# RG-LRU gate products as pairs of 64-row matmuls, with keys, merge chunk and tail in another order

### What is the reference?

```python
h = rms_norm(x, pre_norm_w)
z = einsum('bsd,de->bse', h, w_in) + b_in        # 1024 tokens x 9232 columns
q, k, v, f_logit, gate_a, x_r, gate_r, mg_a, mg_r = split_columns(z)
y_a = forgetting_attention(q, k, v, log_sigmoid(f_logit)) * silu(gate_a) @ w_branch_a   # 16 heads of 64
xc = causal_depthwise_conv(x_r, conv_w, conv_b)                # 4 taps
xb = xc.reshape(bsz, seq, 16, 64)
r = sigmoid(einsum('bsgi,gij->bsgj', xb, rg_wa) + rg_ba)       # 16 blocks of 64x64
i = sigmoid(einsum('bsgi,gij->bsgj', xb, rg_wx) + rg_bx)
a = exp(-8 r softplus(-lam)); h_t = a h_(t-1) + sqrt(1 - a^2) (i xc)
y_r = (h_t * silu(gate_r)) @ w_branch_r
x = x + rms_norm((sigmoid(mg_a) * y_a + sigmoid(mg_r) * y_r) @ w_out, post_norm_w)
```

### What was edited?

Both gates' 64x64 weights of a block now stand side by side in 64 rows of one 128x128 tile (for the lower block in the opposite order). A gate step covers 512 tokens: for each of the three split products one matmul on rows 0 to 63 into the first bank and one on rows 64 to 127 into the second. Four sigmoids of 64x512 take the place of one of 128x1024. The chunk `("ma", 0)` moves from round 1 to round 4, between the two gate steps of tile 4, of which the first comes later than before. For the last channel tile ScalarE writes both copies of each key half, where a DMA made the second, and the last two heads' scores, probabilities and value products stand earlier among the branch products. GpSimd splits only two slabs; VectorE the rest. The split of the forget sums and its DMA stand earlier. VectorE's order in the tail follows TensorE's.

```diff
-FILL1 = {1: ("ma", 0), 2: ("ga", 1), 6: ("mr", 0)}
-FILL2 = {0: ("ga", 0), 1: ("gr", 1), 3: ("q", 1), 5: ("ma", 1)}
+FILL1 = {2: ("ga", 1), 6: ("mr", 0)}
+FILL2 = {0: ("ga", 0), 1: ("gr", 1), 3: ("q", 1), 4: ("ma", 0), 5: ("ma", 1)}
...
-        if i == 4:
-            jobs.append(("xr", 5, 1))
         if i in FILL1:
             jobs.append((*FILL1[i], 4))
         if i in FILL2:
             jobs.append((*FILL2[i], 4))
+        if i == 4:
+            jobs.append(("xr", 5, 1))
...
-POOL_LO = POOL_LO_START + [FIRST[job] for job in (("wr", 3), ("wr", 6), ("wa", 1), ("wa", 4))]
+POOL_LO = POOL_LO_START
...
                 def gate_weights(i):
-                    if i == 0:
-                        pool.wait_ge(s_zero, 5)
-                    else:
+                    if i:
                         pool.wait_ge(s_gwlo, i)
-                    for b in range(2):
-                        rows = slice(b * HD, (b + 1) * HD)
-                        pool.dma_start(gw_raw[rows, :, rows], gate_w[i, rows, :, :]).then_inc(s_gw, 16)
+                    pool.dma_start(gw_raw[:, :], gate_w[i]).then_inc(s_gw, 16)
...
-                    pool.wait_ge(s_i, j + 1)
+                    pool.wait_ge(s_i, 4 * j + 4)
...
-                def gate_r_sigmoid(i):
-                    act.wait_ge(s_gp, 2 * i + 1)
-                    nc.scalar.activation(r_t, ps_s[:, :], ACT.Sigmoid, bias=par("ba", i)).then_inc(s_r, 1)
-
-                def gate_i_sigmoid(i):
-                    act.wait_ge(s_gp, 2 * i + 2)
-                    nc.scalar.activation(i_t[:, :], ps_s[:, :], ACT.Sigmoid, bias=par("bx", i)).then_inc(s_i, 1)
+                    act.wait_ge(s_gw, 16 * (i + 1))
+                    nc.scalar.activation(gw_hi[:, :], gw_raw[:, :], ACT.Copy).then_inc(s_gwhi, 1)
+
+                def gate_sigmoids(i, g):
+                    act.wait_ge(s_gp, 2 * i + g + 1)
+                    cols = slice(g * BANK, (g + 1) * BANK)
+                    for rows, of in ((ROWS_0, ps_s[ROWS_0, 0:BANK]), (ROWS_1, ps_s[ROWS_1, BANK:2 * BANK])):
+                        nc.scalar.activation(r_t[rows, cols], of, ACT.Sigmoid, bias=par("ba", i, rows)).then_inc(s_r, 1)
+                    for rows, at, of in ((ROWS_0, ROWS_1, ps_s[ROWS_1, 0:BANK]), (ROWS_1, ROWS_0, ps_s[ROWS_0, BANK:2 * BANK])):
+                        nc.scalar.activation(i_t[rows, cols], of, ACT.Sigmoid, bias=par("bx", i, at)).then_inc(s_i, 1)
...
-                    if i == 4:
-                        gate_r_sigmoid(4)
...
+                    if i == 4:
+                        gate_sigmoids(4, 0)
+                        hi_until(LAST[f2] + 4)
+                        merge_sigmoid(f2)
+                        after(f2)
                         gates_rest(4)
...
-                keys_hi(i)
+                finished(act, ("k", i))
+                act.wait_ge(s_s, 2 * i)
+                for h, rows, other in ((0, ROWS_0, ROWS_1), (1, ROWS_1, ROWS_0)):
+                    nc.scalar.activation(k_hi[rows, h, :], ps_b[rows, :], ACT.Identity, bias=par("k", i, rows)).then_inc(s_khi, 1)
+                    nc.scalar.activation(k_hi[other, h, :], ps_b[rows, :], ACT.Identity, bias=par("k", i, rows)).then_inc(s_kcopy, 1)
+                    if h == 0:
+                        hi_until(FIRST["wr", 4])
                 pv_half(b)
-                hi_until(FIRST["wr", 4])
-                hi_until(FIRST["wr", 5])
+                hi_until(FIRST["wr", 6])
...
                     i, h = divmod(u, 2)
                     if h == 0:
-                        pe.wait_ge(s_kdup, 32 * (i + 1))
+                        if i == CT - 1:
+                            pe.wait_ge(s_kcopy, 2)
+                        else:
...
-                        pe.wait_ge(s_i, i + 1 if i < 4 else min(i + 2, CT))
+                        pe.wait_ge(s_r, 4 * (i + 1 if i < 4 else min(i + 2, CT)))
+                        pe.wait_ge(s_i, 4 * (i + 1 if i < 4 else min(i + 2, CT)))
...
-                        pe.wait_ge(s_r, i + 1)
-                    for b in range(2):
-                        cols = slice(b * BANK, (b + 1) * BANK)
-                        for p, (w, z) in enumerate(((gw_hi, xc_hi), (gw_hi, xc_lo), (gw_lo, xc_hi))):
-                            last = mm(ps_s[:, cols], w[:, g, :], z[:, cols], start=(p == 0), stop=(p == 2))
+                        pe.wait_ge(s_r, 4 * i + 2)
+                        pe.wait_ge(s_i, 4 * i + 2)
+                    cols = slice(g * BANK, (g + 1) * BANK)
+                    for p, (w, z) in enumerate(((gw_hi, xc_hi), (gw_hi, xc_lo), (gw_lo, xc_hi))):
+                        for b, rows in enumerate((ROWS_0, ROWS_1)):
+                            last = mm(ps_s[:, b * BANK:(b + 1) * BANK], w[rows, :], z[rows, cols], start=(p == 0), stop=(p == 2))
...
-                    if i == 4:
-                        gates(4, 0)
                     tile_part("k", i, ps_b, KT // 2, KT)
                     pv(b)
                     if f1:
                         chunk(f1)
                     pe.wait_ge(s_plo, 2 * b + 2)
-                    if i == 1:
-                        gates(j, 0)
+                    if i == 4:
+                        gates(4, 0)
                         chunk(f2)
-                        gates(j, 1)
-                    elif i == 4:
                         gates(4, 1)
                         pe.wait_ge(s_osum, 2 * i)
                         tile_part("xr", 5, ps_a, 0, KT)
+                        bank_free(f2)
                         values(q, 0)
                         values(q, 1)
...
-                branch("wr", 0, 6, ps_a, ur_hi, gate_r)
+                branch("wr", 0, 4, ps_a, ur_hi, gate_r)
                 pe.wait_ge(s_osum, HEADS - 2)
                 scores(a)
-                branch("wr", 6, KT, ps_a, ur_hi, gate_r)
-                pe.wait_ge(s_klo, 2 * CT)
-                branch("wa", 0, 1, ps_b, ua_hi, gate_a)
+                branch("wr", 4, 7, ps_a, ur_hi, gate_r)
                 turn_probs(a)
                 scores(b)
-                branch("wa", 1, 3, ps_b, ua_hi, gate_a)
+                branch("wr", 7, KT, ps_a, ur_hi, gate_r)
+                pe.wait_ge(s_klo, 2 * CT)
+                branch("wa", 0, 2, ps_b, ua_hi, gate_a)
                 pv(a)
                 turn_probs(b)
-                branch("wa", 3, 5, ps_b, ua_hi, gate_a)
+                branch("wa", 2, 4, ps_b, ua_hi, gate_a)
                 pv(b)
-                branch("wa", 5, KT, ps_b, ua_hi, gate_a)
+                branch("wa", 4, KT, ps_b, ua_hi, gate_a)
...
-    rows += [one[n] for n in ("conv_b", "rg_ba", "rg_bx", "rg_lambda")]
+    rows += [one["conv_b"], one["rg_ba"], one["rg_bx"].reshape(CT, 2, HD)[:, ::-1].reshape(D), one["rg_lambda"]]
...
-    gate_w = np.ascontiguousarray(np.stack([one["rg_wa"], one["rg_wx"]], axis=2).reshape(CT, P, 2, HD))
+    pairs = np.stack([one["rg_wa"], one["rg_wx"]], axis=2).reshape(CT, 2, HD, 2, HD)
+    gate_w = np.ascontiguousarray(np.stack([pairs[:, 0], pairs[:, 1, :, ::-1]], axis=1).reshape(CT, P, P))
```

More of the change, by code:

```diff
@@ L44 @@
 R_PRM = {name: n for n, name in enumerate(PRM)}
+ROWS_0, ROWS_1 = slice(0, HD), slice(HD, P)
 TILES = [TT - 2, TT - 1] + list(range(TT - 2))
 PAIRS = TT // 2
-FILL1 = {1: ("ma", 0), 2: ("ga", 1), 6: ("mr", 0)}
-FILL2 = {0: ("ga", 0), 1: ("gr", 1), 3: ("q", 1), 5: ("ma", 1)}
+FILL1 = {2: ("ga", 1), 6: ("mr", 0)}
+FILL2 = {0: ("ga", 0), 1: ("gr", 1), 3: ("q", 1), 4: ("ma", 0), 5: ("ma", 1)}
 VALUES = {2: 1, 4: 2, 6: 3}
@@ L178, in build @@
         stage = sb("stage", [P, BANK])
-        gw_hi = sb("gw_hi", [P, 2, P], f32r)
-        gw_raw = sb("gw_raw", [P, 2, P])
-        gw_lo = sb("gw_lo", [P, 2, P], f32r)
+        gw_hi = sb("gw_hi", [P, P], f32r)
+        gw_raw = sb("gw_raw", [P, P])
+        gw_lo = sb("gw_lo", [P, P], f32r)
         half = sb("half", [P, 2 * P])
@@ L244, in build @@
             "r_ready", "i_ready", "tanh_ready", "sqrt_ready", "decay_ready", "i_times_x", "rg_step", "ur_ready"))
+        s_kcopy = sem("k_other_half_by_act")
         s_khi, s_klo, s_kdup, s_crow0, s_crow, s_qone = (sem(n) for n in (
@@ L359, in _ @@
                 pool.dma_start(bf[:, 0:1], bf_d).then_inc(s_bf_in, 16)
-                pool.wait_ge(s_zero, 5)
+                pool.wait_ge(s_zero, 4)
                 pool.dma_start(c_d[2], pad_mask.to_broadcast([HEADS, SEQ])).then_inc(s_c_out, 16)
@@ L407, in _ @@
                 nc.gpsimd.tensor_tensor(f_1, f_1, valid_b[0:HEADS, :], ALU.mult).then_inc(s_logf, 1)
+                keys_other_half(0)
                 pool.wait_ge(s_chi, 1)
                 pool.dma_start(c_d[0], f_hi.bitcast(f32)).then_inc(s_c_out, 16)
-                keys_other_half(0)
                 pool.wait_ge(s_clo, 1)
@@ L426, in _ @@
                 mask_rows(CT - 1)
[L427 to L430, removed]
             @block.scalar
@@ L565, in conv_first @@
                     act.wait_ge(s_xrz, i + 1)
-                    act.wait_ge(s_zero, 6)
+                    act.wait_ge(s_zero, 5)
```

(100 more changed lines are left out.)

### Where does the old version spend its time?

One profiled execution on the slowest core, in us unless ns is written; L12 is line 12 of the kernel. 1 busy time (PEld: TensorE's weight loads), 2 busy tenths in 40 slices (PEclk: granted clock), 3 DMA queues, 4 the chain that ended last, 5 costly groups with the idle time before them and its releaser, 6 DMA issues. The chain is left out here.

```text
span 528.4 us, 6367 instructions; the slowest of 8 cores (521.1 to 528.4 us)
## 1 busy us (share of the span) xinstructions
PE 466.0 (88%) x2460; PEld 393.4 (74%) x2460; DVE 349.6 (66%) x433; ACT 307.4 (58%) x380; POOL 89.4 (17%) x87
## 2 busy tenths in 40 slices
PE   4899998899499979999966899799799899985975
PEld 2799886678388879888745699588678788864854
DVE  4677598499639862757593481745669637777883
ACT  5474559739574867428843735526466584682841
POOL 1024030500040004000500401200050030232000
PEclk9999999999899999999986999989979999998889
DMA  8905449712831440216200210311610805869401
GB/s 214 315 2 127 140 112 260 202 42 89 190 125 43 109 131 6 83 40 175 95 18 6 79 42 1 84 42 49 190 47 14 227 1 160 281 186 331 160 0 41
DMA packets 17468, 58.87 MB, mean 111 GB/s; under 512 B 2749, under 2 KB 2749, under 8 KB 17438
## 3 DMA queue, kind: packets, MB, share of 16 engines
q1 hardware_dynamic: 14482, 51.98, 32.7%
q0 software_dynamic: 2800, 6.40, 5.0%
q10 hardware_dynamic: 156, 0.08, 0.1%
HBM read 53.87 MB, written 0.72 MB: 103 GB/s over the span
## 5 line engine op out<-in xcount | busy, mean ns | idle before, releaser
L816 DVE TENSOR_TENSOR w_lo<-w_lo_f,w_hi 128x1024 fp32r<-128x1024 f32 (+2 forms) x67 | 81.5, 1236 | 34.8 <-ACT w_hi L443 34.7
L443 ACT ACTIVATE w_hi<-w_lo_f 128x1024 fp32r<-128x1024 f32 (+2 forms) x71 | 72.3, 1042 | 29.3 <-DMA w_lo_f<-in_slabs 29.0
L1301 PE MATMUL ps_x<-w_hi,h_hi 128*128 128x256 f32 x192 | 54.7, 285 | 3.0 <-DVE w_lo L816 3.0
L1302 PE MATMUL ps_x<-w_lo,h_hi 128*128 128x256 f32 x192 | 54.3, 283 | 0.0
L1303 PE MATMUL ps_x<-w_hi,h_lo 128*128 128x256 f32 x192 | 54.3, 283 | 0.0
L607 ACT ACTIVATE probs<-ps_s,ngm 128x1024 f32<-128x1024 f32 x16 | 17.8, 1115 | 44.8 <-DVE ngm L1002 44.8
L1238 PE MATMUL ps_a<-h_hi,w_hi 128*128 128x512 f32 x128 | 41.9, 409 | 2.2 <-DVE half L1020 1.9
L1238 PE MATMUL ps_b<-h_hi,w_hi 128*128 128x512 f32 x128 | 40.9, 401 | 0.0
L1238 PE MATMUL ps_a<-h_lo,w_hi 128*128 128x512 f32 x128 | 40.6, 399 | 0.0
L1238 PE MATMUL ps_a<-h_hi,w_lo 128*128 128x512 f32 x128 | 40.1, 395 | 0.0
L1238 PE MATMUL ps_b<-h_lo,w_hi 128*128 128x512 f32 x128 | 40.0, 394 | 0.0
(11 more groups left out here) (288 smaller groups left out, 1116.5 us busy)
## 6 DMA issues: line engine op xcount, KB each, us to landing
w_lo_f<-in_slabs SPq DMA_DIRECT2D x68, 512.0 KB, 6.3
k_hi<-k_hi POOLq DMA_DIRECT2D x16, 256.0 KB, 7.8
h_lo_f<-in_slabs SPq DMA_DIRECT2D x4, 1024.0 KB, 16.0
p_t_f<-in_x SPq DMA_DIRECT2D x2, 512.0 KB, 14.8
merge<-in_b_merge POOLq DMA_DIRECT2D x2, 512.0 KB, 7.7
xpad_f<-in_slabs SPq DMA_DIRECT2D x2, 512.0 KB, 5.2
xc_f<-in_slabs SPq DMA_DIRECT2D x2, 512.0 KB, 8.7
xc_hi_f<-in_slabs SPq DMA_DIRECT2D x2, 512.0 KB, 11.2
```

The source lines that it names most:

```text
L443: nc.scalar.activation(w_hi[:, m % RING_HI, 0:width(m)], raw_slab(m), ACT.Copy).then_inc(s_whi, 1)
L816: nc.vector.tensor_tensor(lo_slab(m), raw_slab(m), w_hi[:, m % RING_HI, 0:width(m)].bitcast(f32), ALU.subtract).then_inc(s_wlo, 1)
L1301: mm(dst, h_hi[:, kt, tok], whi[:, cols], start=(kt == 0), stop=False)
L1302: mm(dst, h_hi[:, kt, tok], wlo[:, cols], start=False, stop=False)
```

### How fast was the old version?

| | before |
|---|---|
| time, median of 2 runs | 533.02 us (532.82 to 533.22) |
| time of the profiled execution | 530.17 us |
| span of the profiled core, and of all cores | 528.4 us; 521.1 to 528.4 us |
| TensorE matmul, share of the span | 466.0 us (88%), 2460 instructions |
| TensorE weight load | 393.4 us (74%) |
| VectorE | 349.6 us (66%) |
| ScalarE | 307.4 us (58%) |
| GpSimd | 89.4 us (17%) |
| mean granted TensorE clock of that core | 0.956 |

### What did the forecast say?

The prediction took TensorE to bound the kernel, busy 466.0 of 528.4 us. From 533 us it took 6 for pairs, 6 for the tail, 5 and 2 for waits, and added 3 for sigmoids: 517 us, range 507 to 527.

### Faster or slower?

Change in run time: +1.2%.

| | before | after |
|---|---|---|
| time, median | 532.67 us (10 runs, 527.49 to 543.71) | 538.74 us (11 runs, 534.86 to 544.04) |
| ratio, 95% interval | | 1.0119 (1.0081 to 1.0157) |
| span of the profiled cores | 521.1 to 528.4 us | 526.0 to 536.6 us |
| ScalarE busy, slowest core | 307.4 us | 335.2 us |

A forecast was written before the change was run, and what follows sets the result against it.

The forecast's parts named there:

- the two matmuls of a pair stream together: Gate products: paired 64-row matmuls overlap, saving 11 us; mode changes lose an estimated 5 us; net 6 us.
- eight sigmoids of 64x512 instead of two of 128x1024: Gate steps: some 20 us more of ScalarE; the exchange between gate halves and the scores wait, 3 us back.
- the tail gives 6 us: End of kernel: ScalarE writes both key halves, scores come earlier, slabs' low parts leave GpSimd; 6 us saved.
- the rounds give 7 us: Rounds: 5 us from the xc_lo wait before gates(4, 0), 2 us from the first round's slab wait.
- The warning that the kernel might take 535 us: Gate steps: unoverlapped pairs, array drains and 20 us of sigmoids eat the order's gain: 535 us; within 2% got 0.18.

The follow-up runs named there:

- the new tail alone: Kernel before plus only ScalarE's key copies, the last two heads earlier and four slabs split by VectorE, not GpSimd: 528.6 to 534.6 us, ratio 0.9965.

### Why was the prediction wrong?

The main cause: the narrow sigmoids. A gate step leaves each gate in half of the partitions of a bank, so ScalarE empties it with four sigmoids of 64x512, and each takes 0.68 us, as long as one of 128x512 (0.685 us). Sixteen sigmoids of 128x1024 had taken 17.8 us, the 64 narrow ones take 43.7, and ScalarE runs them between two products that wait for it. Experiments in both directions show it. The marks below are the starts of the mask matmul that ends the scores of a head (us, means over the cores of one profiled execution whose granted clock was 0.945 or more):

| order | gate products | sigmoids | head 0 | head 2 | head 6 | head 8 | head 10 | head 12 | end |
|---|---|---|---|---|---|---|---|---|---|
| old | full height | 128x1024 (before) | 105.7 | 156.9 | 256.5 | 333.3 | 383.2 | 435.8 | 525.1 |
| new | full height | 128x1024 (the order alone) | 108.9 | 151.5 | 250.8 | 331.1 | 374.9 | 429.4 | 517.6 |
| new | pairs | 128x512 | 110.4 | 152.9 | 252.4 | 331.8 | 375.8 | 429.9 | 517.9 |
| new | full height | 64x512 | 108.0 | 153.2 | 255.9 | 338.4 | 387.9 | 442.3 | 530.4 |
| new | pairs | 64x512 (the change) | 108.9 | 153.5 | 257.8 | 339.3 | 388.6 | 442.3 | 530.4 |

With wide sigmoids head 12 is reached at 429 to 430 us, with narrow ones at 442.3 us, and whether the products are pairs or full height makes no difference that the table shows. So 26 us more of sigmoids put 13 us on the end, and the new order takes 7.5 us off it. By the time of the slowest core the kernel with the new order and the old gate form (the order alone) took 522.0 and 523.3 us, 0.9768 of before (0.9618 to 0.9917), and the change 1.0119 (1.0081 to 1.0157).

How a narrow sigmoid turns into time shows in round 1. ScalarE, then TensorE, after, on core 7 (start us, us):

```profile
132.89 2.23 ACT L548 ACTIVATE k_hi<-ps_b,prm 64x1024 fp32r<-64x1024 f32 x2
135.14 0.38 ACT L618 ACTIVATE half<-ps_a 64x256 f32<-64x256 f32 x1
135.54 2.00 ACT L439 ACTIVATE w_hi<-w_lo_f 128x1024 fp32r<-128x1024 f32 x2
137.56 1.28 ACT L577 ACT_TABLE_LOAD   x1
138.86 1.39 ACT L577 ACTIVATE xpad_f<-ps_s,prm 64x512 f32<-64x512 f32 x2
140.27 1.39 ACT L579 ACTIVATE i_t_f<-ps_s,prm 64x512 f32<-64x512 f32 x2
```

```profile
136.60 0.39 PE L1255 MATMUL ps_x<-w_hi,h_lo 128*128 128x512 f32 x1
141.81 0.79 PE L1376 MATMUL ps_s<-xc_hi,gw_hi 64*128 64x512 f32 x2 [4.82 <-ACT i_t_f L579]
...
143.38 1.22 PE L1241 MATMUL ps_a<-h_hi,w_hi 128*128 128x512 f32 x2
144.40 1.05 PE L1241 MATMUL ps_a<-h_lo,w_hi 128*128 128x512 f32 x2
...
147.75 0.62 PE L1241 MATMUL ps_a<-h_hi,w_lo 128*128 128x512 f32 x2
...
151.29 0.47 PE L1335 MATMUL ps_s<-k_hi,q_st 128*128 128x512 f32 x1
```

And the same two engines in the kernel with the order alone:

```profile
137.22 1.28 ACT L579 ACT_TABLE_LOAD   x1
138.51 1.11 ACT L579 ACTIVATE xpad_f<-ps_s,prm 128x1024 f32<-128x1024 f32 x1
```

```profile
136.76 0.39 PE L1260 MATMUL ps_x<-w_hi,h_lo 128*128 128x512 f32 x1
139.68 0.80 PE L1379 MATMUL ps_s<-xc_hi,gw_hi 128*128 128x512 f32 x1 [2.53 <-ACT xpad_f L579]
...
142.41 0.82 PE L1246 MATMUL ps_a<-h_hi,w_hi 128*128 128x512 f32 x2
143.06 0.63 PE L1246 MATMUL ps_a<-h_lo,w_hi 128*128 128x512 f32 x2
...
148.43 0.47 PE L1339 MATMUL ps_s<-k_hi,q_st 128*128 128x512 f32 x1
```

Up to 137 us both are alike: ScalarE has just worked through keys and weight slabs and loads the sigmoid's table, while TensorE runs out of its half chunk at 136.6 us. One sigmoid later, TensorE goes on at 139.68 us; four sigmoids later, at 141.81. Of these 2.1 us the pairs take back 1.2 us (143.38 less 141.81 is 1.57 us, 142.41 less 139.68 is 2.73, both at the lower clock). Then the clock adds 1.9 us: after the longer wait two matmuls of the next tile take 1.05 us until 147 us and 0.62 us thereafter, while after the shorter wait they are at 0.63 us from 143 us on. The granted clock shows it, by stretches (us, busy us of TensorE, weight loads, VectorE, ScalarE, GpSimd, then the clock, DMA share and GB/s), of the change and then of the order alone:

```profile
141.80:147.70 5.90, 5.89 (x16) 4.32 (x17) 3.12 (x3) 5.80 (x8) 0.74 (x1) 0.50 0.22 64
147.80:152.00 4.20, 4.20 (x22) 3.51 (x21) 0.00 (x0) 4.14 (x5) 4.12 (x3) 1.00 0.00 0
```

```profile
139.70:143.00 3.30, 3.30 (x8) 2.63 (x9) 3.23 (x6) 2.66 (x4) 0.00 (x0) 0.52 0.58 211
143.10:149.00 5.90, 5.90 (x30) 4.89 (x29) 1.38 (x2) 5.84 (x6) 5.07 (x3) 1.00 0.00 0
```

0.50 is 1.2 GHz and 1.00 is 2.4 GHz. The scores that start at 148.43 us in the one start at 151.29 in the other: 2.9 us in one round on this core. Over all cores the change lies behind the kernel with the order alone by 2.0 us at head 2, 7.0 at head 6, 13.7 at head 10, and 12.8 at the end. How the loss of the later rounds splits into waits and clock wasn't taken apart.

The steps of the forecast, one by one:

- That the two matmuls of a pair stream together, and that after the edges 6 us are left. Near on the engine: the overlap is complete and gives 0.69 us a step, the edges cost 0.4 us (0.09 and 0.11 us over the 0.23 us rhythm, on entering and again on leaving), so 0.3 us are left, 4.7 us at 16 steps. The Trainium skill, page "TensorEngine Tiling (Array Packing)", section Key Properties, says that different tiles can execute in parallel and that changing the tiling mode drains the array; the 0.23 us rhythm of pairs and the 0.4 us at their edges agree. But as time of the kernel it didn't come: with sigmoids of 128x512, the pairs end at 517.9 us by the mean of the cores, where full-height products with 128x1024 sigmoids end at 517.6. TensorE was busy 3.7 us less (457.7 against 461.5), and waited 4.1 us more (53.7 against 49.6, means of eight cores). This term measured about nothing.
- That eight sigmoids of 64x512 instead of two of 128x1024 put 20 us more on ScalarE, of which 3 us reach the end, since ScalarE is busy only 58%. This is the step that failed. The duration was near (0.68 us each, 43.7 less 17.8 or 25.9 us more in all), the share that reaches the end wasn't: 13 us and not 3. The busy share is an average over the span; in round 1 the sigmoids come right behind the keys' high parts and two slabs and ahead of the recurrence and the next scores, with no slack there.
- That the tail gives 6 us. The 4.8 us wait before the last scores went, but with the new tail alone the kernel took 0.9965 of before (0.9882 to 1.0047), and the stretch from head 12 to the end went from 89.3 to 88.0 us. So 1.3 us came and not 6; waits of 8.7 us for merge and for low parts of slabs stand there, where before had 6.4 us for merge, probabilities and gate_a.
- That the rounds give 7 us: 5 for the wait for xc_lo before gates(4, 0), 2 for the wait for a slab in the first round. In sum it is near: head 12 comes at 429.4 and not at 435.8 us with the order alone, 6.4 us. Its parts are not, so that is partly luck. From head 0 to head 2 the order saves 8.6 us, as the merge chunk left this round, and from head 6 to 8 it costs 3.5 us, as the chunk came there. From head 8 to 10 it saves 6.1 us more. Ahead of head 0 it loses 3.2 us, where on core 7 TensorE waits 4.8 us for a slab and not 1.2. A wait of 5.8 us for xc_lo stands before gates(5, 0) in place of the one of 6.6 us before gates(4, 0). The moves within the rounds weren't run one by one.
- The warning that the kernel might take 535 us had the delay by the sigmoids right, and tied it to pairs that don't overlap; they did overlap.

So, by the means of the cores, the order gave 7.5 us (6.4 up to head 12, 1.1 in the tail), the gate form took 12.8 us, and 5.3 us are left as loss. By the slowest core the kernel ended 6 us slower (532.67 to 538.74 us).

### What carries over to other kernels?

When small matmuls are packed side by side, count first what empties the banks: here a sigmoid over half of the partitions cost as much as over all (0.68 and 0.685 us for 512 columns), so a layout that put each result into half of the partitions needed 64 sigmoids of 512 columns where 32 over all partitions would hold as many results. Ask whether that engine stands between two dependent products, not how busy it is on average. When a chunk of work is moved, look for the wait's new place: here the wait for xc_lo moved from tile 4 to tile 5 and shrank by less than 1 us on the core that was read. And compare the mean over cores: core 7 alone showed no loss from the change, and in the two kernels with narrow sigmoids it differed by 4.8 us at head 12, where the means agree.

### What did the runs show of the hardware?

- Pairs of 64-row float32 matmuls on upper and lower rows with 512 columns into two banks start 0.23 us apart (second and third pair of a step), as single 128-row ones do; a step of three pairs among 128-row matmuls costs 0.4 us at its edges.
- A sigmoid of 512 columns takes 0.68 us from 64 partitions and 0.685 us from 128; one of 1024 columns from 128 partitions takes 1.12 us. By these, 512 more columns cost 0.43 us and the start an estimated 0.25 us. The Trainium skill, page "ScalarE: Activation LUTs", section What ACT_TABLE_LOAD costs, gives 0.28 us plus 0.83 ns an element for a tile of 128 partitions with a per-partition bias; by that 512 elements would take an estimated 0.71 us and 1024 1.13 us, and these rows agree within 4%.
- After the 4.8 us wait of the first round TensorE stayed at 1.2 GHz for about 6 us of work (granted clock 0.50 from 141.8 to 147.7 us), after the 2.5 us wait in the kernel with the order alone for about 3 (0.52 from 139.7 to 143.0 us): 1.05 us for two matmuls against 0.62. This is one pair of stretches; what set their lengths isn't shown.
